# Moving squares, normalisations and output tiles between the steps of the attention stages of a transformer layer

**Profile.** The page is one execution under the profiler, slowest core; times in us unless marked ns, Lnnn a source line. Parts: engine busy times, 40 slices in busy tenths (PEclk is TensorE's granted clock), DMA queues, the critical chain, the costliest instruction groups (busy, mean ns, idle before and its releaser), DMA issues.

```text
span 677.2 us, 13057 instructions; the slowest of 8 cores (668.3 to 677.2 us)
## 1 busy us (share of the span) xinstructions
PE 582.5 (86%) x4265; PEld 359.6 (53%) x4265; DVE 323.1 (48%) x720; ACT 300.4 (44%) x640; POOL 39.3 (6%) x84
## 2 busy tenths in 40 slices
PE   0066979778896989877999999999999999999996
PEld 0042436336543544434566566666666667666762
DVE  4844785564676377663542153252234225325332
ACT  4123586677476454663353254234333415423231
POOL 7030001001100000101010000000000000000000
PEclk9999889895999598996999999999999999999999
DMA  7999997956650323629999410010001001001001
GB/s 184 166 153 143 220 171 148 188 111 181 103 167 1 61 46 100 135 56 159 163 171 168 87 63 1 1 63 2 1 1 64 1 1 64 1 1 59 6 1 63
DMA packets 15423, 58.85 MB, mean 87 GB/s; under 512 B 3212, under 2 KB 4992, under 8 KB 11392
## 3 DMA queue, kind: packets, MB, share of 16 engines
q0 software_dynamic: 9504, 48.32, 38.1%
q1 hardware_dynamic: 5856, 9.70, 4.8%
HBM read 86.80 MB, written 6.95 MB: 138 GB/s over the span
## 4 chain that ended last, share of the span: by engine, by line
PE 68%; DVE 10%; DMA 9%; issue 7%; ACT 5%; POOL 1%; DVEq 0%; ACTq 0%; POOLq 0%
PE ps L796 22%; PE ps L821 18%; PE ps L683 5%; DMA w<-w_ff 5%; DMA w_uqr_bf<-w_uqr 4%; PE ps L806 4%; PE ps L620 3%; PE ps L482 2%; PE ps L614 2%; PE ps L531 2%; PE ps L721 2%; PE ps L632 1%; PE ps L517 1%; PE ps L747 1%; ACT PT L1105 1%
## 5 line engine op out<-in xcount | busy, mean ns | idle before, releaser
L796 PE MATMUL ps<-h2T,w 128*128 128x256 bf16 x1536 | 197.3, 274 | 3.6 <-ACT rl L1132 1.4
L796 PEld LDWEIGHTS ps<-h2T,w 128*128 128x128 bf16 x1536 | 149.8, 98 | 58.9 <-issue 5.8
L821 PE MATMUL ps<-w,hid 128*128 128x512 bf16 x640 | 160.2, 379 | 0.0
L1132 ACT ACTIVATE rl<-ps 128x256 f32<-128x256 f32 x192 | 73.3, 383 | 181.4 <-PE ps L796 176.0
L1653 DVE TENSOR_TENSOR hid<-rl 128x256 bf16<-128x256 f32 x160 | 67.2, 423 | 151.7 <-ACT rl L1132 146.4
L821 PEld LDWEIGHTS ps<-w,hid 128*128 128x128 bf16 x640 | 60.9, 98 | 46.9
L1105 ACT ACTIVATE PT<-ps 128x1024 bf16<-128x1024 f32 x56 | 56.9, 1022 | 24.2 <-PE ps L721 24.1
L683 PE MATMUL ps<-w_o_bf,catT 128*128 128x512 bf16 x192 | 48.5, 400 | 1.8 <-DVE otmp L1570 1.2
L806 PE MATMUL ps<-w,hidl 128*128 128x512 bf16 x128 | 32.0, 379 | 0.0
L472 PE MATMUL ps<-sT,wmA 128*128 128x2 bf16 x128 | 4.1, 165 | 31.7 <-DVE modB L1248 18.0
L1570 DVE TENSOR_TENSOR otmp<-ps,G_a 128x512 f32<-128x512 f32 x24 | 16.5, 690 | 31.1 <-ACT junk L1054 30.9
(11 more groups left out here) (268 smaller groups left out, 721.7 us busy)
## 6 DMA issues: line engine op xcount, KB each, us to landing
w<-w_ff POOLq DMA_DIRECT2D x16, 1024.0 KB, 17.3
wmB<-w_mod POOLq DMA_DIRECT2D x8, 1024.0 KB, 10.7
wmA<-w_mod POOLq DMA_DIRECT2D x4, 1024.0 KB, 20.9
xfP<-xp POOLq DMA_DIRECT2D x8, 512.0 KB, 11.3
xfS<-xs POOLq DMA_DIRECT2D x4, 512.0 KB, 8.6
xfO<-xs POOLq DMA_DIRECT2D x4, 512.0 KB, 36.6
w_o_bf<-w_o POOLq DMA_DIRECT2D x1, 2048.0 KB, 18.1
x<-xs POOLq DMA_DIRECT2D x4, 512.0 KB, 14.2
```

The costliest lines, as they stand in the source:

```text
L796: mm = pe.matmul(b.ap[:, 0:256], w1[fc // 4][:, kc, (fc % 4) * 128:(fc % 4 + 1) * 128], h2T[sg % 2][:, kc, :], start=kc == 0, stop=kc == 7)
L821: mm = pe.matmul(b.ap, hid[r][:, i * 128:(i + 1) * 128], w2[fc // 4][:, fc % 4, half * 512:(half + 1) * 512], start=fc == 0, stop=fc == 31)
L1132: act.activation(out=rl[fc % 2][:, :], in_=b.ap[:, 0:256], func=AF.Relu).then_inc(b.out_act.mark(("f1", sg, fc)))
```

**Old kernel.**

| what | value |
|---|---|
| measured, 3 runs | median 679.25 us (lowest 677.63) |
| the profiled execution | 678.36 us; span of its slowest core 677.2 us |
| spans of the eight cores | 668.3 to 677.2 us, mean granted clock 0.951 to 0.967 |
| TensorE (PE) busy | 582.5 us, 86% |
| VectorE (DVE) busy | 323.1 us, 48% |
| ScalarE (ACT) busy | 300.4 us, 44% |
| L796 and L821, feed-forward matmuls | 197.3 us and 160.2 us |
| L683, output projection | 48.5 us over 192 matmuls |
| L1105, exponentials | 56.9 us over 56 |

**Computes.**

```python
def _layer(x, mod, p, ctx_ckv=None, ctx_kr=None, rope=None):
    shift_a, scale_a, gate_a, shift_f, scale_f, gate_f = mod
    h = _rms(x, p['g_attn_pre']) * (1.0 + scale_a) + shift_a
    proj = h @ p['w_in']                       # 1024 -> 256 + 128 + 32 + 512 + 512
    cq, ckv, kr = proj[..., :i0], proj[..., i0:i1], proj[..., i1:i2]
    u, v = jax.nn.gelu(proj[..., i2:i3]), jax.nn.gelu(proj[..., i3:])
    q = (_rms(cq, p['g_q']) @ p['w_uq']).reshape(B, T, MLA_HEADS, QK_NOPE + QK_ROPE)
    ckv = _rms(ckv, p['g_kv'])
    ...
    attn = _attend(q, k, val)                  # 8 heads, softmax, values of 64
    sgu = _sgu(u, v, p['w_sgu'], p['b_sgu'], p['g_sgu'], p['beta_sgu'])
    mix = jnp.concatenate([attn, sgu], axis=-1) @ p['w_o']
    x = x + gate_a * _rms(mix, p['g_attn_post'])
    h = _rms(x, p['g_ffn_pre']) * (1.0 + scale_f) + shift_f
    f = jnp.square(jax.nn.relu(h @ p['w_ff1'])) @ p['w_ff2']
    x = x + gate_f * _rms(f, p['g_ffn_post'])
    return x, ckv, kr

def _sgu(u, v, w_sgu, b_sgu, g_sgu, beta_sgu):
    vn = _layernorm(v, g_sgu, beta_sgu).reshape(B, T // CHUNK, CHUNK, SGU_HEADS, SGU_HEAD_DIM)
    mixed = jnp.einsum('gpq,bnqgc->bnpgc', w_sgu, vn) + b_sgu.T[:, :, None]
    return u * mixed.reshape(B, T, SGU_WIDTH)
```

**Change tried.** The squares of P1's input, and the reciprocal root after them, move on ScalarE from P0's projections to the new part `z` in the last steps of the long attention. P1's normalisation (`y`) moves to step 0 of P0's attention and its front (`f`) starts there too, spread over steps 0 to 6. Output tiles go in pairs. The reciprocal root for the gating's value normalisation moves behind the first exponentials of each attention, and VectorE's four `vn` operations become the part `v`, two at a time. The feed-forward preparation (`p`) of P1's attention begins in step 1 and ends in step 6, where it ran from step 5 to step 7. The first output tiles wait for the `vn` operation whose memory they take, and no longer for the last one.

```diff
--- before.py
+++ after.py
@@ -379,27 +379,30 @@
 
 
 
-    WEAVE = {"S": ["kk", "", "m", "kx", "m", "xx", "xx", "xx", "kxx", "m", "xx", "xx", "mx", "x", "xms", "x", "xm", "xx", "xx", "km",
-                   "s", "m", "ky", "sy", "tym", "sy", "kym", "kym", "kyt", "fm", "fm", "ffm", "tff", "mff", "f", "fm", "f", "f", "f", ""],
-             "P0": ["oo", "oy", "oyff", "tsfffs", "sfffs", "tof", "ooff", "tooff"],
-             "P1": ["o", "o", "os", "tos", "os", "tops", "opp", "toopp"]}
+
+    WEAVE = {"S": ["kkv", "v", "m", "kx", "m", "xx", "xx", "xx", "kxx", "m", "xx", "xx", "mx", "x", "xms", "x", "xm", "xx", "xx", "km",
+                   "s", "m", "ky", "sy", "tym", "sy", "kym", "kym", "kyt", "fm", "fm", "ffm", "tff", "mff", "fz", "fmz", "fz", "fz", "fz", ""],
+             "P0": ["yyvooff", "vff", "ooff", "tsff", "sooff", "tsff", "soof", "to"],
+             "P1": ["voo", "vp", "oos", "tsp", "oosp", "tsp", "oop", "to"]}
 
     def weave(g, n, parts):
         for part in WEAVE[g][n]:
-            next(parts[part], None)
+            if part in parts:
+                next(parts[part], None)
 
     def side_banks():
 
         at = {}
         o = {g: [[("o", g, t, half)] for t in range(4) for half in range(2)] + [[]] for g in ("S", "P0")}
         f = {g: [[("h", g, kc)] for kc in range(8)] + [[("lat", g, t)] for t in range(4)] + [[]] for g in ("P0", "P1")}
-        contents = {"S": {"m": [[("m", j, i)] for j in LAST_MODS for i in range(2)], "k": [[("K", "S", k)] for k in LATE_K], "f": f["P0"], "y": [[]] * 7,
+        contents = {"S": {"m": [[("m", j, i)] for j in LAST_MODS for i in range(2)], "k": [[("K", "S", k)] for k in LATE_K], "f": f["P0"], "y": [[]] * 7, "z": [[]] * 5,
                           "x": [[]] + [[("h", "O", kc)] for kc in range(8)] + [[("lat", "O", t)] for t in range(4)] + [[], [], [], [("ckvT", "O")]] + [[(kind, "S", k)] for kind, k in OTHER]},
                     "P0": {"o": o["S"], "f": f["P1"], "y": [[]] * 2},
                     "P1": {"o": o["P0"], "p": [[]] + [[("h2", 0, 2 * i), ("h2", 0, 2 * i + 1)] for i in range(4)]}}
         for g in ("S", "P0", "P1"):
             contents[g]["s"] = [[("sgu", g, k)] for k in range(4)]
             contents[g]["t"] = [[("t", g, p)] for p in range(3)]
+            contents[g]["v"] = [[]] * 2
             n = 0
             for parts in WEAVE[g]:
                 for part in parts:
@@ -692,7 +695,8 @@
 
         def attention(g):
             steps = steps_of(g)
-            parts = {"S": {"t": turns(g), "m": mods(), "k": late_keys(g), "s": sgu(g), "f": front("P0"), "x": other(), "y": normalised("P0")}, "P0": {"t": turns(g), "o": out_proj("S"), "s": sgu(g), "f": front("P1"), "y": normalised("P1")},
+            parts = {"S": {"t": turns(g), "m": mods(), "k": late_keys(g), "s": sgu(g), "f": front("P0"), "x": other(), "y": normalised("P0")},
+                     "P0": {"t": turns(g), "o": out_proj("S"), "s": sgu(g), "f": front("P1"), "y": normalised("P1")},
                      "P1": {"t": turns(g), "o": out_proj("P0"), "s": sgu(g), "p": prep_first()}}[g]
 
             def scores(n):
@@ -973,7 +977,6 @@
                     evac_K(g, k)
 
         def projections(g):
-            nxt = {"S": "O", "P0": "P1", "P1": None}[g]
             for n in range(8):
                 i, b = n % 4, S[n % 2]
                 if n < 4:
@@ -990,19 +993,16 @@
                     act.wait_ge(*S[1].full.at(("cqnT", g)))
                     act.activation(out=cqnT[:, 1, :], in_=S[1].ap.bitcast(BF16)[:, 1024:1536], func=AF.Copy, scale=cols[:, 33:34]).then_inc(S[1].out_act.mark(("cqnT", g)))
                 evac_beside(g, n)
-                if n == 7:
-
-                    act.wait_ge(*ln_dve.at((g, 3, "mv")))
-                    act.activation(out=stat[:, 24:28], in_=stat[:, 29:36:2], func=AF.Ln, scale=1.0, bias=eps_col[:, 0:1]).then_inc(stats_act.mark(("v", g, "ln")))
-                    act.wait_ge(*stats_act.at(("v", g, "ln")))
-                    act.activation(out=stat[:, 24:28], in_=stat[:, 24:28], func=AF.Exp, scale=-0.5).then_inc(stats_act.mark(("v", g, "rstd")))
-                if nxt == "P1" and n >= 4:
-                    square(nxt, i)
-                if nxt == "O" and n == 6:
+                if g == "S" and n == 6:
                     square("O", 0)
                     square("O", 1)
-            if nxt == "P1":
-                x_rstd(nxt)
+
+        def value_rstd(g):
+
+            act.wait_ge(*ln_dve.at((g, 3, "mv")))
+            act.activation(out=stat[:, 24:28], in_=stat[:, 29:36:2], func=AF.Ln, scale=1.0, bias=eps_col[:, 0:1]).then_inc(stats_act.mark(("v", g, "ln")))
+            act.wait_ge(*stats_act.at(("v", g, "ln")))
+            act.activation(out=stat[:, 24:28], in_=stat[:, 24:28], func=AF.Exp, scale=-0.5).then_inc(stats_act.mark(("v", g, "rstd")))
 
         def other():
             yield
@@ -1021,13 +1021,16 @@
                     evac_K("S", k)
                 yield
 
+        def squares(g):
+            for t in range(4):
+                square(g, t)
+                yield
+            x_rstd(g)
+            yield
+
         def normalised(g):
             if g == "P0":
-                for t in range(4):
-                    square(g, t)
-                    yield
-                x_rstd(g)
-                yield
+                yield from squares(g)
             yield
             yield
 
@@ -1097,12 +1100,15 @@
 
         def attention(g):
             steps = steps_of(g)
-            parts = {"S": {"t": turns(g), "m": mods(), "k": late_keys(g), "s": sgu(g), "f": front("P0"), "x": other(), "y": normalised("P0")}, "P0": {"t": turns(g), "o": out_proj("S"), "s": sgu(g), "f": front("P1"), "y": normalised("P1")},
+            parts = {"S": {"t": turns(g), "m": mods(), "k": late_keys(g), "s": sgu(g), "f": front("P0"), "x": other(), "y": normalised("P0"), "z": squares("P1")},
+                     "P0": {"t": turns(g), "o": out_proj("S"), "s": sgu(g), "f": front("P1"), "y": normalised("P1")},
                      "P1": {"t": turns(g), "o": out_proj("P0"), "s": sgu(g), "p": prep_first()}}[g]
 
             for n in range(len(steps)):
                 act.wait_ge(*S[n % 2].full.at(("s", g, n)))
                 act.activation(out=PT[n % 3][:, :], in_=S[n % 2].ap, func=AF.Exp, scale=ATTN_SCALE).then_inc(S[n % 2].out_act.mark(("s", g, n)))
+                if n == 0:
+                    value_rstd(g)
                 if g != "S":
                     weave(g, n, parts)
                     continue
@@ -1494,15 +1500,20 @@
                     cp.then_inc(kr_dve.mark((g, "all")))
                 if 2 <= n < 6:
                     value_stats(g, n - 2)
-            dve.wait_ge(*stats_act.at(("v", g, "rstd")))
-            for t in range(4):
-                dve.wait_ge(*ln_dve.at((g, t, "gain")))
-                dve.scalar_tensor_tensor(out=vn[:, t, :], in0=gv[:, t, :], scalar=stat[:, 24 + t:25 + t], in1=beta_bc[:, :], op0=ALU.mult, op1=ALU.add).then_inc(ln_dve.mark((g, t, "vn")))
             if g == "S":
 
                 for i in (4, 5):
                     cp = dve.tensor_copy(KTs[i][64:96, 0:768], KTs[0][64:96, 0:768])
                 cp.then_inc(kr_dve.mark(("S", "last")))
+
+        def value_norm(g):
+            for t in range(4):
+                if t == 0:
+                    dve.wait_ge(*stats_act.at(("v", g, "rstd")))
+                dve.wait_ge(*ln_dve.at((g, t, "gain")))
+                dve.scalar_tensor_tensor(out=vn[:, t, :], in0=gv[:, t, :], scalar=stat[:, 24 + t:25 + t], in1=beta_bc[:, :], op0=ALU.mult, op1=ALU.add).then_inc(ln_dve.mark((g, t, "vn")))
+                if t % 2:
+                    yield
 
         def other():
             x_norm("O", range(4))
@@ -1563,8 +1574,10 @@
                     dve.wait_ge(*stats_act.at(("o2", g, t, half)))
                     if half == 0 and t >= 2:
                         dve.wait_ge(*x1_dve.at((g, t - 2)))
+                    if half == 0 and t < 2:
+
+                        dve.wait_ge(*ln_dve.at(("P0" if g == "S" else "P1", 2 * t + 1, "vn")))
                     if t + half == 0:
-                        dve.wait_ge(*ln_dve.at(("P0" if g == "S" else "P1", 3, "vn")))
                         if g != "S":
                             dve.wait_ge(*x1_dve.at(({"P0": "S", "P1": "P0"}[g], 3)))
                     dve.tensor_tensor(out=otmp[t % 2][:, half * 512:(half + 1) * 512], in0=b.ap, in1=G_a[:, c, half * 512:(half + 1) * 512], op=ALU.mult).then_inc(
@@ -1603,8 +1616,9 @@
 
         def attention(g):
             steps = steps_of(g)
-            parts = {"S": {"t": turns(g), "m": mods(), "k": late_keys(g), "s": sgu(g), "f": front("P0"), "x": other(), "y": normalised("P0")}, "P0": {"t": turns(g), "o": out_proj("S"), "s": sgu(g), "f": front("P1"), "y": normalised("P1")},
-                     "P1": {"t": turns(g), "o": out_proj("P0"), "s": sgu(g), "p": prep_first()}}[g]
```

(3 more changed lines are left out.)

**After the run.** The kernel now needs 0.72% less time.

The changed kernel took 672.91 us (median of 4 runs, 672.81 to 673.21) against 679.32 us of the kernel before. That is 6.4 us faster by the medians, where 14 were forecast. The ratio is 0.9928, with a 95% interval of 0.9905 to 0.9951, which is 4.9 us (3.3 to 6.5). One of the four runs of the kernel before took 761.99 us, in a slower state of the chip, and the ratio leaves it out.

What follows compares the result with a forecast made beforehand. TensorE was held to lose time to waits and clock from P0's attention on, with the weight stream full from 314 us. Gains of 12 + 4 less 2 took 14 us off 679: 665 us, range 656 to 675.

Steps and rivals of the forecast that it cites:

- Where the end is set: Feed-forward: P1's last gating product releases the full weight stream; further feed-forward gains, such as 4 us of idle, mostly become waits.
- The failed step: P0's attention and P1's projections: 3 us of wait, 6 us of clock less 1, 4 us at projections: 12 us.
- A term put at nothing: P0's projections: no gain listed there; for the moved squares only a 1 us cost on ScalarE in the long attention.
- The clock: P0's attention after 216 us: full clock saves 2 and 4 us in two stretches, 1 us still lost.
- P1's attention: 4 us: P1's attention, gating product held behind feed-forward statistics: preparing from step 1 gives 3 us, later value normalisation 1 us.
- Two us against it: Costs: 1 us for squares on ScalarE in the long attention, 1 us of clock lost to waits for weights.
- The way to the other side: P0's attention: VectorE serial with both norms in step 0, clock halved, starved weight waits; about 680 us, no separate chance.

**Why the prediction was right in kind and too large.**

**Main cause of the measured outcome.** The end of the kernel followed the point that releases the last feed-forward weights, P1's last gating product, and that point came only 4.7 us earlier (298.9 to 294.2 us, a mean over the eight cores), as did the end of the span. Stage by stage these are 2.4 us from P0's projections (23.1 to 20.7 us), 1.3 us from P0's attention (47.70 to 46.36), 1.7 us from P1's projections (22.24 to 20.58) and 0.8 us lost between P1's first exponentials and the release (25.1 to 25.9). With P0's steps alone put back the release was at 298.6 us, and the kernel took 681.5 us, against 679.7 us of the kernel before beside it.

**Where the end is set: right.** It was said that the end follows P1's last gating product, through a full weight stream, and that what the feed-forward gains beyond that turns into waits. From that release to TensorE's going on with the last load of the first matrix it was 74.3 us before and 73.7 us after on the slowest core. Over the cores of the kernels that waited it was 71 to 76 us. Before the change four of the eight cores waited for that load, 0.9 to 1.9 us; after it all eight did, 0.8 to 4.1 us. With P0's steps put back, the feed-forward started 3.5 us earlier than before the change on an unmoved release, and the span ended 1.7 us later. Without the last two weight loads the changed kernel's feed-forward ran to the end in 362.0 us instead of 365.3, and no core waited.

**The failed step: 12 us from P0's attention and P1's projections.** The sum took 3 us of the wait for the normalised x, 5 us of clock, and 4 us for the wait for the rotary keys. Measured: 3.0 us as a mean (1.3 and 1.7). The two waits did go, 4.8 us for the normalised x and 4.2 us for the rotary keys. In their place VectorE made others: 5.7 us for the read-out of head 6, 2.3 us for gate products, and 2.3 us in four smaller ones. All waits from 198 to 262 us sum to 10.3 us on the slowest core, from 11.1. Putting both waits down as gains assumed that VectorE had a free place for the work. But its operations ran in the order of their queue, and the new order put 3.0 us of latent normalisation (240.02 to 243.02 us), none of which head 7 needed, ahead of the operation that head 7 did need.

**A term put at nothing: P0's projections, 2.4 us.** Of moving P1's squares and the reciprocal roots away the prediction counted only the cost, 1 us in the long attention, and 1 us gained in P1's attention. The largest single piece of the measured gain came from where they had stood. Before the change 2.3 us of them ran on ScalarE between its table load and P0's first exponentials (204.51 to 206.79 us), and TensorE waited 1.6 us for these exponentials; after it nothing stood there and the wait was gone. P0's projections took 23.1 us on every core of both kernels with the old order and 20.7 us on every core of the six with the new one. The total owes more than a third of its size to this piece, which nobody had forecast: that it came out at 6.4 us and not lower is luck.

**That the new wait is order and not load** was shown in part. The same normalisation moved behind head 6 took the wait from 5.7 to 2.7 us, and brought a wait of 2.3 us for ScalarE's first gelu, which needs the last residual addition. Moved behind that addition too, the 2.3 us became 0.6 us for the keys. P0's attention then took 42.9 us as a mean, 3.4 us less than in the changed kernel. Neither order made the whole kernel faster (673.6 and 673.8 us). In the second one the release was 1.1 us earlier than in the changed kernel, and the way from release to end 2.2 us longer, 376.4 against 374.2 us. Of these 2.2 us, 1.2 lie before TensorE goes on with the last load of the first matrix, and 1.0 behind it. Why the stream delivered later in that kernel was not settled.

**The clock: 5 us of it were put into those 12.** Part of it came. From 200 to 260 us the cores were granted 0.83 to 0.91 before and 0.89 to 0.94 after. On the slowest core it was still 0.57 from 216 to 224 us, and again from 240 to 248 us, in the new hole. It came back in P1's projections, though: from 254 to 260 us the slowest core was granted 0.72 before and 1.00 after. With the latent normalisation behind the residual addition, where no wait was longer than 2.7 us, two cores were granted 1.00 from 200 to 260 us.

**P1's attention: 4 us, wrong for what counts.** It was said that the last gating product was held behind the feed-forward statistics. It was, and that hold went: before the change VectorE stood 2.0 us for the statistics and normalised for 1.4 us just ahead of it; after the change it waited there for TensorE's gating matmuls. But TensorE came to the last of them later, 23.4 us after P1's first exponentials against 19.1 us, as the slowest core now waited 4.1 us in three pieces for VectorE's normalisation of heads, which stands behind the paired output tiles (1.3 us in one piece with P1's steps put back). From P1's first exponentials to the release it took 25.1 us before and 25.9 us after, and 25.6 us with P1's steps put back. The early preparation brought the feed-forward's start forward by 1.6 us against those steps, and that turned into waits for weights.

**Two us against it: too little.** The feed-forward to the end grew by 2.2 us as a mean, 1 being forecast for the clock. On the slowest core the wait for weights rose from 1.28 to 3.35 us, and the next eight matmuls took 1.48 us instead of 1.03. The squares in the long attention, put at 1 us, cost about half a us by the least disturbed cores: from the first exponentials of S to the transposes of P0's latents it was 91.9 us on the fastest cores before and 92.4 us after. The other cores took up to 95.5 and 95.1 us.

**The way to the other side** (VectorE as the serial path through both norms in step 0, the clock still halved, starved weight waits) had the kind of mechanism right and its place wrong. VectorE's order did make the new waits, but the large one came from the latent normalisation in step 6, and the clock was not halved throughout. The longer waits for weights did come. With P0's steps put back they were up to 6.2 us, the clock was 0.76 behind the longest, and the kernel took 681.5 us.

**What to carry to other kernels.**

When work moves to an earlier step, look for what the engine that takes it over must do next for the engine that bounds, and put the moved work behind it: a wait that disappears counts only if no other takes its place in the same queue. Count the place that the work leaves, too: the 2.4 us of P0's projections were the largest gain here, and the forecast had put nothing there. If a full stream of loads stands between a stage and the end, forecast the moment that releases the stream, and treat an earlier start of the consumer as worth nothing, or less than nothing where the longer wait is followed by a lower clock. For a time that is that of the slowest of eight cores, compare stages over all cores: 3 us gained in a stage can be invisible beside a scatter of 8 us in when the cores reach it.

**What the hardware showed that was not expected.**

Cores that run the same instructions reached P0's first exponentials at 199.1 to 203.2 us in one execution of the changed kernel, and at 200.1 to 208.0 us in that of the kernel with the normalisation moved behind the residual addition, where the granted clocks of the cores were 0.956 to 0.971. And a wait mostly cost more than its length. In the changed kernel it was 300.7 to 300.8 us from TensorE's going on with the last load to the end on the four cores that had waited 0.8 to 1.3 us for it, and 302.2 to 302.4 us on the four that had waited 3.1 to 4.1 us. Behind a wait of 6.2 us, with P0's steps put back, it was 303.5 us. The length of the wait does not decide it alone: behind waits of 2.0 to 2.1 us it was 302.4 us on one core and 300.7 us on another, and 300.7 us behind one of 3.2 us.
